# The expert layer: activations weighed in place by gates straight from PSUM, and 32 tokens moved from the dense to the gathered path

### What does this kernel compute?

```python
x = layer_norm(ALPHA * x + mixed @ w_out[l], ln1_g[l], ln1_b[l])
...
e = (take_along_axis(i1, ci // PEER_TOPK) * PEER_NKEYS
     + take_along_axis(i2, ci % PEER_TOPK))        # 128 experts for each token
g = jax.nn.softmax(sc, axis=-1)
hid = jnp.einsum('thkd,td->thk', u[e], xt)
act = jax.nn.gelu(hid, approximate=False)
out = jnp.einsum('thk,thkd->td', g * act, v[e])
...
x = layer_norm(ALPHA * x + ffn, ln2_g[l], ln2_b[l])
```

### What was edited?

One buffer of 128 blocks x 224 tokens (112 KB of each partition) now holds activations and gates together, so nothing of either goes to DRAM. To make it fit, the last 32 dense tokens leave the dense path: their 128 expert slots are folded over the partitions into 32 more u rows and 32 more v rows (`extra_row`), and the ring of gathered rows has 8 slots in place of 12. The dense path has 224 tokens in both products. `combine` now takes v as the stationary operand and the activations as the moving one, with an output turned the other way, so that the sums are copied out and transposed at the end (`copy_sums`, `turn_sums`), and the partial sums of the extra tokens are folded by one product. While the `hidden` blocks run, ScalarE writes the gelu of a block into the buffer where the gates have not come yet and into a small ring where they have; for each four tokens VectorE multiplies the buffer's activations of the blocks so far by the gates in PSUM (`take_gates`, reading with steps), and ScalarE copies the gates of the blocks to come (`copy_gates`, reading densely and writing with steps). The gate is put into the one-hot by ScalarE (`scale_hot`) instead of VectorE. x1 of the dense tiles is saved to DRAM (1 MB) and read back for the last norm. The diff, cut to its core:

```diff
-SLOTS = 12
+SLOTS = 8
...
+XT = 32
+KG = P // XT
+XR = NE // KG
+X0 = P - XT
+ALL_ROWS = 4 * NE + 2 * XR
+ND = len(DENSE) * P - XT
+WIDTH = (P, P - XT)
...
+    return QUAD * quads_by(b - 1)
...
-        act_batch = [view(kb, BATCH, ND) for kb in (116, 124, 132, 80)]
-        act_ring = [act_batch[k // BATCH][:, k % BATCH, :] for k in range(RINGED_ACT)]
-        stage = [view(64, EXPERTS, GROUP), view(148, EXPERTS, GROUP)]
-        g_buf = [view(kb, STORED, GBLK, GROUP) for kb in (140, 104)]
-        g_kept = view(0, 2, 84 * KB)[:, :, 64 * KB:80 * KB].rearrange("p g (e t) -> p g e t", t=GROUP)
-        hot = view(164, 2, 2 * QUAD, NK)
+        w_low, w_high = view(48, LOW, ND), view(116, EXPERTS - LOW, ND)
+        hot = view(96, 2, 2 * QUAD, NK)
...
-            def load_gates(b):
-                if b >= 2:
-                    sp.wait_ge(w_ready, GBLK * (b - 1))
-                src = gates_d.rearrange("g p (b n) -> b p g n", b=EXPERTS // GBLK)
-                sp.dma_start(g_buf[b % 2].rearrange("p g c t -> p g (c t)"), src[chunk(b * GBLK) // GBLK]
-                             ).then_inc(g_in[b % 2], 16)
-            def spill(b):
-                sp.wait_ge(act_done, BATCH * (b + 1))
-                if b >= 2:
-                    batch_spilled(sp, b - 2)
-                sp.dma_start(act_d[b], act_batch[b % len(act_batch)].rearrange("p c t -> p (c t)")
-                             ).then_inc(spilled[b % 2], 16)
-            def load_act(b):
-                first = EXPERTS - SPILL + BATCH * b
-                sp.wait_ge(o_done, first + BATCH - RINGED_ACT)
-                if b >= 2:
-                    sp.wait_ge(w_ready, first - BATCH)
-                sp.dma_start(act_batch[(SPILL + first) // BATCH % len(act_batch)].rearrange("p c t -> p (c t)"), act_d[b]
-                             ).then_inc(act_back[b % 2], 16)
+                sp.dma_start(v_buf[i % VBUFS], v_cols[i]).then_inc(v_in[i % VBUFS], 16)
+            def load_extra():
+                for g in range(KG):
+                    to, slots = slice(g * XT, (g + 1) * XT), slice(g * XR, (g + 1) * XR)
+                    sp.dma_start(x_eidx[to, :], x_index[X0:P, slots]).then_inc(x_in, 16)
+                    sp.dma_start(x_gate[to, :], gate_w[X0:P, 1, :, :].rearrange("p h k -> p (h k)")[:, slots]).then_inc(x_in, 16)
...
-            def sums(i, n, half):
-                return mm(bank[:, 2 * n + half, :], act_slot(i)[:, n * P:(n + 1) * P],
-                          v_buf[i % VBUFS][:, half * 512:(half + 1) * 512],
-                          start=i == 0, stop=i == EXPERTS - 1, skip_group_check=True)
+            def sums(i, m, tokens):
+                return mm(bank[:, m // 2, m % 2 * 256 + tokens.start:m % 2 * 256 + tokens.stop],
+                          v_buf[i % VBUFS][:, m * P:(m + 1) * P], w_block(i)[:, tokens],
+                          start=i == 0 and m % 2 == 0, stop=i == EXPERTS - 1, skip_group_check=True)
...
             def combine(i):
 
-                pe.wait_ge(w_ready, i + 1)
+                w_done(i)
                 pe.wait_ge(v_in[i % VBUFS], 16 * (i // VBUFS + 1))
-                for n in range(len(DENSE)):
-                    for half in range(2):
-                        last = sums(i, n, half)
+                for m in range(KC):
+                    last = sums(i, m, slice(0, ND))
                 last.then_inc(o_done, 1)
...
+            def last_sums(n, b):
+                if n:
+                    pe.wait_ge(yT_out, b + 1)
+                for m in (2 * b, 2 * b + 1):
+                    for i in range(EXPERTS - LAST, EXPERTS):
+                        if n == m == 0:
+                            w_done(i)
+                            pe.wait_ge(v_in[i % VBUFS], 16 * (i // VBUFS + 1))
+                        last = sums(i, m, slice(n * P, n * P + WIDTH[n]))
+                last.then_inc(o_done, 1)
+            def turn_sums(n, b):
+                pe.wait_ge(yT_out, 4 * n + b + 1)
+                for m in (2 * b, 2 * b + 1):
+                    last = turn(bank[0:WIDTH[n], 4 + 2 * n + m // 4, m % 4 * P:(m % 4 + 1) * P],
+                                yT[:, m, n * P:n * P + WIDTH[n]], ident[:, :])
+                last.then_inc(y_turned, 1)
+            def fold_extra():
+                pe.wait_ge(x_acc_ready, 1)
+                for half in range(2):
+                    last = mm(bank[X0:P, 6 + half, :], fold[:, :], x_acc[:, half * 512:(half + 1) * 512], start=True, stop=True)
+                last.then_inc(x_folded, 1)
...
             def gelu(c):
 
                 act.wait_ge(h_done, c + 1)
-                if c >= FIRST:
-                    act.wait_ge(o_done, c - FIRST + 1)
-                elif c >= RINGED_ACT and c % BATCH == 0:
-                    batch_spilled(act, (c - RINGED_ACT) // BATCH)
-                fn(act_ring[c % RINGED_ACT], bank[:, 4 + c % 2, 0:ND], ACT.Gelu).then_inc(act_done, 1)
+                n, src = ahead(c), bank[:, 4 + c % 2, 0:ND]
+                if n:
+                    k = weighed_by(c) - 1
+                    if k >= len(act_new):
+                        act.wait_ge(w_ready, k + 1 - len(act_new))
+                    last = fn(act_new[k % len(act_new)][:, 0:n], src[:, 0:n], ACT.Gelu)
+                if n < ND:
+                    last = fn(w_block(c)[:, n:ND], src[:, n:ND], ACT.Gelu)
+                last.then_inc(act_done, 1)
...
-            def copy_gates(q):
+            def copy_gates(q, c):
 
                 act.wait_ge(g_done, q + 1)
-                g, k = divmod(q, GROUP // QUAD)
-                if g >= 2 and k == 0:
-                    act.wait_ge(g_stored[g % 2], 16 * (g // 2))
-                fn(stage[g % 2][:, :, k * QUAD:(k + 1) * QUAD].rearrange("p e t -> p t e"),
-                   bank[:, 6 + q % 2, :].rearrange("p (t e) -> p t e", t=QUAD), ACT.Copy).then_inc(g_out, 1)
-                if k == GROUP // QUAD - 1 and g < STORED:
-                    act.wait_ge(g_out, q + 1)
-                    nc.scalar.dma_start(gates_d[g], stage[g % 2].rearrange("p e t -> p (e t)")).then_inc(g_stored[g % 2], 16)
+                fn(w_high[:, c + 1 - LOW:, q * QUAD:(q + 1) * QUAD].rearrange("p e t -> p t e"),
+                   bank[:, 6 + q % 2, :].rearrange("p (t e) -> p t e", t=QUAD)[:, :, c + 1:], ACT.Copy).then_inc(g_out, 1)
+            def scale_hot(q):
+                act.wait_ge(hot_raw, q + 1)
+                d, t = divmod(q * QUAD, P)
+                for j in range(QUAD):
+                    one = hot[:, q % 2, QUAD + j, :]
+                    last = fn(one, one, ACT.Copy, scale=gT[d][:, t + j:t + j + 1])
+                last.then_inc(hot_ready, 1)
...
+            def extra_row(r):
+                phase, k = divmod(r - 4 * NE, XR)
+                if phase == 0:
+                    if k == 0:
+                        dve.wait_ge(row_used, 4 * NE)
+                        dve.sem_inc(route_gate, 1)
+                        both_stats(acc[1])
+                        norm_scale(1, acc[1], std2_ready, y2_ready, ln2_gb)
+                        dve.wait_ge(x_in, 16 * 3 * KG)
+                    dot_row(r, x_rep, x_hid, k)
+                    return
+                if k == 0:
+                    dve.wait_ge(row_used, r)
+                    dve.sem_inc(hid_ready, 1)
+                    dve.wait_ge(gelu_done, 4)
+                    steps(lambda: v.tensor_tensor(x_wv[:, :], x_hid[:, :], x_gate[:, :], ALU.mult))
+                    dve.wait_ge(o_done, XREP_AT + 4)
+                add_row(r, (x_acc, x_rep)[k % 2], x_wv, k, k < 2)
+                if k == XR - 1:
+                    dve.wait_ge(row_used, r + 1)
+                    v.tensor_tensor(x_acc, x_acc, x_rep, ALU.add).then_inc(x_acc_ready, 1)
...
-            def one_hots(d, first):
-                dve.wait_ge(pick_out, 2 * (d + 1))
-                for q in range(d * QUADS // len(DENSE), (d + 1) * QUADS // len(DENSE)):
-                    if q >= 2:
-                        dve.wait_ge(g_done, q - 1)
-                    ts = slice(q * QUAD - d * P, (q + 1) * QUAD - d * P)
-                    both = [P, 2, QUAD, NK]
-                    out = hot[:, q % 2, :, :].rearrange("p (k j) e -> p k j e", k=2)
-                    steps(lambda: v.tensor_tensor(out, iota[:, :].unsqueeze(1).unsqueeze(1).to_broadcast(both),
-                                                  idxT[d][:, :, ts].unsqueeze(3).to_broadcast(both), ALU.is_equal))
-                    v.tensor_tensor(out[:, 1, :, :], out[:, 1, :, :],
-                                    gT[d][:, ts].unsqueeze(2).to_broadcast([P, QUAD, NK]), ALU.mult).then_inc(hot_ready, 1)
-                    rows_until(first + HOT_ROWS * (q + 1) // QUADS)
-            def weigh(i):
-                if i < EXPERTS - SPILL:
-                    dve.wait_ge(act_done, SPILL + i + 1)
-                else:
-                    b = (i - (EXPERTS - SPILL)) // BATCH
-                    dve.wait_ge(act_back[b % 2], 16 * (b // 2 + 1))
```

(188 more changed lines are left out.)

192 lines of the change are left out of this document (87 added, 105 removed).

### Where does the old version spend its time?

One profiled execution on the slowest core, in us unless ns is written; L12 is line 12 of the kernel. 1 busy time (PEld: TensorE's weight loads), 2 busy tenths in 40 slices (PEclk: granted clock), 3 DMA queues, 4 the chain that ended last, 5 costly groups with the idle time before them and its releaser, 6 DMA issues.

```text
span 1607.5 us, 17999 instructions
## 1 busy us (share of the span) xinstructions
PE 1534.6 (95%) x6542; PEld 1090.8 (68%) x6542; DVE 1115.6 (69%) x2434; ACT 274.6 (17%) x543; POOL 618.2 (38%) x516
## 2 busy tenths in 40 slices
PE   7999998689999879999999999999999999999998
PEld 7798687555558446788889999888844444444443
DVE  1413899877769948999949888899564545555472
ACT  2601114711010111111123333333100000000000
POOL 0000646537655522212215555567443342424210
PEclk9999998879999879999999999999999999999999
DMA  8586988758999866788879999999999999999972
GB/s 324 178 285 220 357 313 295 268 197 316 412 393 383 314 260 209 280 302 296 297 265 362 414 414 417 414 412 406 409 372 384 382 390 386 391 389 384 405 260 90
DMA packets 142856, 532.39 MB, mean 331 GB/s; under 512 B 15024, under 2 KB 30128, under 8 KB 130480
## 3 DMA queue, kind: packets, MB, share of 16 engines
q0 software_dynamic: 73728, 268.47, 44.3%
q1 hardware_dynamic: 68176, 250.19, 41.4%
q10 hardware_dynamic: 864, 12.58, 1.8%
HBM read 503.92 MB, written 27.26 MB: 330 GB/s over the span
## 4 chain that ended last, share of the span: by engine, by line
PE 74%; DVE 11%; DMA 7%; issue 4%; ACT 2%; SPq 0%; POOL 0%; another core or an unknown queue 0%; DVEq 0%
PE bank L899 27%; PE bank L875 22%; PE bank L763 7%; PE bank L855 6%; DMA arena<-u_d,arena 5%; DVE arena L1210 4%; PE bank L893 2%; PE bank L775 2%; PE bank L777 2%; DMA arena<-u_cols_d 1%; PE bank L605 1%; DVE arena L1229 1%; DMA arena<-w_items_d 1%; DVE arena L1437 1%; PE bank L579 1%
## 5 line engine op out<-in xcount | busy, mean ns | idle before, releaser
L1655 POOL DMA_INDIRECT arena<-u_d,arena x256 | 343.1, 1340 | 419.1 <-DVE arena L1592 167.1
L1655 POOL DMA_INDIRECT arena<-v_d,arena x256 | 275.0, 1074 | 496.2 <-DVE arena L1229 411.2
L875 PE MATMUL bank<-arena 128*128 128x256 f32 x2048 | 456.0, 381 | 5.5 <-DMA arena<-u_cols_d 5.5
L899 PE MATMUL bank<-arena 128*128 128x512 f32 x1024 | 439.6, 592 | 0.0
L875 PEld LDWEIGHTS bank<-arena 128*128 128x128 f32 x2048 | 386.0, 191 | 56.2 <-issue 4.0
L899 PEld LDWEIGHTS bank<-arena 128*128 128x128 f32 x1024 | 194.6, 190 | 244.5 <-issue 242.3
L1210 DVE CUSTOM_DVE_ANT_0 arena<-arena 128x1024 f32<-128x1024 f32 x256 | 303.0, 1220 | 31.3 <-DMA arena<-u_d,arena 30.3
L1229 DVE SCALAR_TENSOR_TENSOR arena<-arena 128x1024 f32<-128x1024 f32 x254 | 320.9, 1285 | 0.3
L1557 DVE TENSOR_TENSOR arena<-arena 128x192 f32<-128x192 f32 x128 | 45.2, 353 | 199.4 <-DMA arena<-act_d 158.6
L855 PE MATMUL bank<-arena 128*128 128x128 f32 (+1 forms) x512 | 122.9, 397 | 15.1 <-issue 13.7
L855 PEld LDWEIGHTS bank<-arena 128*128 128x128 f32 x512 | 80.2, 197 | 54.0 <-issue 23.2
(11 more groups left out here) (203 smaller groups left out, 1100.0 us busy)
## 6 DMA issues: line engine op xcount, KB each, us to landing
arena<-w_items_d SPq DMA_DIRECT2D x66, 1024.0 KB, 9.4
arena<-u_cols_d SPq DMA_DIRECT2D x128, 512.0 KB
arena<-v_cols_d SPq DMA_DIRECT2D x128, 512.0 KB, 12.9
act_d<-arena SPq DMA_DIRECT2D x12, 1024.0 KB
gates_d<-arena ACTq DMA_DIRECT2D x6, 2048.0 KB
arena<-gates_d SPq DMA_DIRECT2D x16, 768.0 KB, 13.1
arena<-act_d SPq DMA_DIRECT2D x12, 1024.0 KB, 15.8
arena<-u_d,arena POOLq DMA_INDIRECT x256
```

The costliest lines, as they stand in the source:

```text
L875: last = mm(bank[:, 4 + c % 2, 0:ND], u_buf[:, c % UBUFS, k, :], B.act_in[:, k, B.n - ND:B.n], start=k == 0, stop=k == KC - 1)
L899: return mm(bank[:, 2 * n + half, :], act_slot(i)[:, n * P:(n + 1) * P], v_buf[i % VBUFS][:, half * 512:(half + 1) * 512], start=i == 0, s ...
L1655: pool.indirect_dma_start(rows[:, r % SLOTS, :], None, table, bass.IndirectOffsetOnAxis(eidx[:, t, k:k + 1], 0)).then_inc(landed[r % SLOTS ...
```

### How fast was the old version?

| what | value |
|---|---|
| timed runs | 1580.42 us, median of 3 (1578.93 to 1584.03) |
| span of the profiled execution | 1607.5 us (mean granted clock 0.971) |
| TensorE matmul busy | 1534.6 us, 95% |
| VectorE busy | 1115.6 us, 69% |
| ScalarE busy | 274.6 us, 17% |
| GpSimd busy | 618.2 us, 38% |
| moved by DMA | 532.39 MB, mean 331 GB/s |

### What was expected?

TensorE, tied with VectorE while gates are spread, was to bound the hidden stage and DMA the combine stage; 33 us won in the first and 445 against 447 us in the second made 35 us off: 1545 us, 8 in 10 between 1505 and 1595.

### What happened to the run time?

| kernel | median us | runs |
|---|---|---|
| before | 1579.68 | 4 (1573.35 to 1584.03) |
| changed | 1551.08 | 4 (1548.96 to 1553.66) |

What follows compares the result with a forecast made beforehand.

Steps and rivals of the forecast that it cites:

- A product with 224 columns takes 0.190 us, a hidden block 3.04 us.: Hidden stage on TensorE: a product of 224 moving columns takes about 0.190 us, sixteen 3.04 us in place of 3.46.
- VectorE has 287 us of work while the gates are spread and TensorE 269, so the two tie, these 72 blocks take 305 us and the stage 475 us.: Hidden stage: VectorE and TensorE tie while gates are spread, 305 us; with 170 us ahead 475 us, 33 us won.
- The 36 us above TensorE's own time: Blocks with gates being spread: 305 us were taken where TensorE needs 269, as VectorE was held tied with it.
- The estimate of 60 us for the gate products: Blocks with gates being spread: VectorE needs some 60 us more for multiplying by the gates.
- The row steps: Blocks with gates being spread: 124 VectorE row steps at 1.28 us each, with 56 one-hots 227 us.
- The combine stage is bound by DMA and needs 445 us to the end.: Combine stage: full DMA moves 172 MB at 405 GB/s in some 420 us; with the tail 445 us against 447.
- The way to a slower kernel that was named: 8-slot ring makes gathers late: spread stage 340 us, combine at 380 GB/s, kernel 1610 us; slower had chance 0.19.
- The row behind it: Profile row cited for late gathers through the 8-slot ring: a u block was once waited for 15.48 us.
- the forecast of 1545 us: Whole kernel: 1545 us, 35 us off, 8 times in 10 between 1505 and 1595; faster 0.74.

### Why was the prediction right, and where it was not?

The kernel went from 1579.7 to 1551.1 us. Two causes of opposite sign make this. The gain comes from the hidden stage, from TensorE's first hidden block to its first combine block, which TensorE paces: its products have 224 moving columns instead of 256, a block takes 3.03 us instead of 3.46, and the stage fell from 508.1 to 441.2 us. With only these products widened to 256 columns again the stage took 495.0 us and the kernel 1598.4 us, 20 us more than before. The loss comes from the last stage, from the first combine block to the end, which grew from 446.9 to 476.6 us: 64 more gathers of 0.52 MB share a full DMA with v, and TensorE, nearly done with its own blocks, stands idle for 72 us until the last of them are there. With the extra gathers and their row steps left out, that stage took 399.1 us; so they cost 77 us and hid the 48 us that TensorE's shorter combine would have given.

- *A product with 224 columns takes 0.190 us, a hidden block 3.04 us.* Right: 3.03 us.
- *VectorE has 287 us of work while the gates are spread and TensorE 269, so the two tie, these 72 blocks take 305 us and the stage 475 us.* This step failed, by 34 us. The stage took 441.2 us, the 72 blocks about 271 us (801 to 1072), close to TensorE's own 269, and TensorE waited for nothing while they ran. The 36 us above TensorE's own time stood in the sum without a row to show them; they measured 2. The estimate of 60 us for the gate products was good: their three groups measured 18.8, 18.7 and 19.1 us. The row steps were priced too high: 110 of the 122 in these blocks were dot products, which took 1.22 us each in both kernels, and 1.28 us is the price of the weighted adds. But the main thing is that VectorE's work can't be added up from the durations of single instructions. By groups it was 281 us, near the forecast, and yet the engine was busy for only 250 of the 271 us, as successive instructions overlap in the record (dot products of 1.22 us start 1.15 us apart). The whole engine over these blocks in the windows view:

```profile
801.00:1072.00 271.00, 271.00 (x1618) 271.00 (x1617) 249.93 (x469) 114.46 (x420) 160.39 (x120) 1.00 0.98 369
```

  Nor did rows come late there: VectorE waited 0.2 us for gathers in this stage, against 20 us before. That the 25 MB of stores no longer fill the DMA (367 GB/s in place of 397 while gates are spread) is the likely reason; it wasn't tested alone.
- *The combine stage is bound by DMA and needs 445 us to the end.* The mechanism was right, the size 32 us short: 476.6 us. With v loaded for every second block alone the kernel took 1477.7 us, and with the extra gathers left out 1481.0 us, so the rows end last and the bandwidth that they share with v paces them. The term was mis-sized twice. The stage moves 180 MB, not 172, which is 20 us at 405 GB/s: 123 blocks of v and 205 rows are indeed 172 MB, but x1, the norm weights, the outputs and other transfers weren't counted (before, it moved 156 MB, not 163). And the rate was taken as one number, 405 GB/s: it was 405 while v was loaded too (1072 to 1420 us), but TensorE's faster blocks ended the loads of v early, and the last 72 us of gathers alone ran at 350 GB/s, some 10 us more for the same bytes. With the combine product the old way round alone, TensorE's work grew by 48 us, v lasted nearly as long as the gathers, and the kernel got 7.8 us faster (1543.3 us).
- *Nothing was counted for the part ahead of the hidden blocks.* That left out a term: with the ring cut from 12 to 8 slots alone the kernel before took 15.5 us more, 6 us of it in the hidden stage (where the changed kernel doesn't pay it) and the rest, by an estimate, ahead of it. The way to a slower kernel that was named, late gathers through 8 slots, is real, but its price was 15 us, far from the 1610 us named for it. The row behind it was misread, too: 15.48 us is how long the DMA of a u block stands in the chain of waits, and TensorE waited 1.6 us for that block:

```profile
1111.10 3.72 PE L875 MATMUL bank<-arena 128*128 128x256 f32 x16 [1.63 <-DMA arena<-u_cols_d]
```

That the forecast of 1545 us was only 6 us off is in good part luck, because its errors had opposite signs: 34 us too much for the hidden stage, 32 us too little for the last one, and about 10 us too little for the first, whose time before is an estimate. What it had right is that the hidden stage gains by its columns and that the last stage, full of DMA, gives nothing.

### What carries over to other kernels?

When work moves from an engine to the DMA, ask which of the two ends last in each stage: here TensorE lost 113 us of work, and only the part in the stage that it paced came through. A full DMA isn't one rate: if a change lets one of two streams end early, the other may not fill the engines alone, and the end gets longer although the bytes are the same (180 MB in 465.7 us with the product the old way round, in 476.6 with it turned). Two engines whose work adds up to within 7% of each other are not yet a loss: here TensorE set the pace with 269 us of work and VectorE added 2 us, where 36 had been forecast. And take an engine's busy time from a window over the whole engine, not from counts times durations: the sum said 281 us, the window 250.

### What did the runs show of the hardware?

- Gathers alone didn't fill the DMA. In the changed kernel 405 GB/s (share 1.03 in most of that stretch) were moved while plain loads ran beside them and 350 GB/s (0.93) once they were alone (1452 to 1524 us). The ring wasn't the limit there: GpSimd waited for VectorE for only 2.8 us of the 72, and went from one gather to the next with a gap of 0.3 us:

```profile
POOL arena L1754 <- issue: 13.4, 44, 0.3
POOL arena L1754 <- DVE x_hid L1244: 2.8, 2, 2.2
```

  It was busy for 50.4 us with 46 gathers, 1.10 us each; with the gap that is 1.4 us for 0.52 MB, or 375 GB/s (an estimate). VectorE was busy for 61 us and waited 10.5 us for rows. So the trace points to the issue on GpSimd, at least until its last gather; this wasn't tested by a run.
- TensorE's clock in its wait. Windows of the changed kernel around the idle stretch:

```profile
1072.00:1420.00 348.00, 348.00 (x1841) 348.00 (x1840) 183.42 (x179) 2.07 (x4) 137.17 (x145) 1.00 1.03 405
1452.00:1524.00 72.00, 3.84 (x20) 3.60 (x20) 60.90 (x72) 2.65 (x6) 50.38 (x46) 0.54 0.93 350
```

  TensorE did 3.8 us of work in these 72 us and the granted clock fell from 1.00 (2.4 GHz) to 0.54 in the mean, and to 0.50, the lower level of 1.2 GHz, where it did nothing (1458 to 1482 and 1500 to 1524 us). The fold behind it, four instructions of 512 columns, ran at 0.51 and took 3.34 us, 0.835 each, where one took 439.48/1024 = 0.429 us in the kernel before; the products behind the fold ran at 1.00. The Trainium skill, "TensorE: Matmul & The Clock Gate", section "What's actually happening", calls the throttled state the default, released by activity; this trace agrees, with 0.50 in the idle stretches and 1.00 behind the fold. The slow fold costs some 2 us here; the wait itself is the loss.
